# Down products of a feed-forward block by seven block products per pair of chunks instead of eight

## What was changed

For chunks 4 to 17 the down product of a pair of chunks, a 768 x 256 matrix (hidden) times a 256 x 1,024 one (weights), is cut into 2 x 2 blocks (384 tokens, 128 hidden features, 512 outputs) and done by seven block products in place of eight. Each of the seven is 3 token tiles x 3 matmuls of 512 columns. GpSimd makes four sums of weight blocks (`row_sums`) in a group of four ring slots, of which two are loaded; VectorE makes four sums of hidden blocks in PSUM, and the hidden values are kept as seven high and low blocks (`hid7`). VectorE adds each of the 21 product tiles into `y`, three of whose four quarters are held as sums meanwhile (`to_sums`, `from_sums`). The seven products of a pair stand between the gate half and the up half of the next pair. In the gate and up halves the third block product is now added in PSUM onto the first one's bank, after ScalarE has copied the first. The diff, cut to its core:

```diff
-FFN_BLOCKS = ((0, 4), (4, 2), (6, 4), (10, 4), (14, 4), (18, 4))
+FFN_BLOCKS = ((0, 4), (18, 4))
+SEVENS = range(PLAIN, FFN_BLOCKS[1][0], 2)
+FFN_GROUPS = [("columns", 0), ("columns", 2), ("rows", 0)]
+for _c in range(PLAIN, CHUNKS, 2):
+    FFN_GROUPS += [("pair", _c, 0)] + ([("seven", _c - 2)] if _c - 2 in SEVENS else []) + [("pair", _c, 1)]
+FFN_GROUPS.append(("rows", 1))
...
-PAIR_BANKS = ((0, 1, 2), (3, 6, 7))
+PAIR_BANKS = ((0, 1, 0, 2, 1, 2, 0), (3, 4, 3, 6, 4, 6, 7))
+PAIR_OUT = ((0, 0, 1), (4, 1, 0), (5, 0, 0), (6, 1, 1))
+PAIR_STEP = (2, 4, 5, 6)
+HID7 = {"A11": 0, "A22": 1, "S3": 2, "S1": 3, "S2": 4, "A12": 5, "S4": 6}
+ORDER7 = (1, 4, 2, 5, 7, 6, 3)
+BANKS7 = {1: (5, 4, 3), 4: (6, 7, 0), 2: (5, 4, 3), 5: (6, 7, 0), 7: (1, 2, 5), 6: (6, 7, 0), 3: (1, 2, 5)}
+CHAINED7 = (2, 5, 3)
...
+    def sevens(b, c):
+        u, base = UNIT["seven", b, c, 0], len(s.d)
+        s.weights(until=u + 3)
+        for n, (p, t, _) in enumerate(STEPS7):
+            ...
+            if t == 2:
+                s.weights()
...
+                elif kind == "row_sums":
+                    ...
+                    pool.tensor_tensor(t12[:, 0:WIDE], b2[:, 0:WIDE], b1[:, 0:WIDE], ALU.subtract).then_inc(row_sum, 1)
+                    pool.tensor_tensor(b2[:, 0:WIDE], b2[:, WIDE:], b2[:, 0:WIDE], ALU.subtract).then_inc(row_sum, 1)
+                    pool.wait_ge(row_sum, n + 1)
+                    pool.tensor_tensor(t12[:, WIDE:], b2[:, WIDE:], t12[:, 0:WIDE], ALU.subtract).then_inc(row_sum, 1)
+                    pool.wait_ge(row_sum, n + 3)
+                    pool.tensor_tensor(t4[:, 0:WIDE], t12[:, WIDE:], b1[:, WIDE:], ALU.subtract).then_inc(row_sum, 1)
...
             def winograd(b, c, g, i, m):
...
-                if i == 3:
+                if i == 2:
                     pe.wait_ge(pair_first, m + 1)
-                elif i == 5 and g:
-                    pe.wait_ge(pair_done, 4 * (m // 2) + 1)
-                elif i >= 4:
-                    pe.wait_ge(pair_sum, 7 * m + i - 3)
+                elif i in (4, 5):
+                    pe.wait_ge(pair_sum, 6 * m + i - 3)
+                elif i == 6 and g == 0:
+                    pe.wait_ge(gate_done, 4 * no + 1)
...
+            def seven(b, c, n, base):
+                ...
+                if n == 0:
+                    no = work.pairs[b, c, 1] // 2
+                    pe.wait_ge(pair_done, splits_to(no + 1))
+                    pe.wait_ge(gate_done, 4 * (no + 2))
+                if t == 0:
+                    pe.wait_ge(w_split, u + (1 if p == 1 else 4))
+                if BEFORE7[n] is not None:
+                    pe.wait_ge(y_done, base + BEFORE7[n] + 1)
+                mm3(ps[:, bank, :], [hid7[:, i, HID7[a], toks(t)] for i in range(2)], unit(u + unit_, column * WIDE, WIDE),
+                    p not in CHAINED7, True, p in CHAINED7).then_inc(out_full, 1)
...
             def winograd(b, c, g, i, m):            # ScalarE
...
+                elif i == 5:
+                    for name, at_, k in (("S3", 6, 1), ("S1", 5, 3), ("S2", 3, 3)):
+                        act.wait_ge(hid_sum, 4 * seven_no(no) + k)
+                        act.activation(hid7[:, 0, HID7[name], :], ps[:, at_, 0:HALF], ACT.Copy).then_inc(pair_hi, 1)
+                elif i == 6:
+                    act.wait_ge(pair_prod, 4 * no + 4)
+                    copied(3)
+                    act.activation(hid7[:, 0, HID7["A12"], :], bank, ACT.Copy).then_inc(pair_hi, 1)
+                    act.wait_ge(hid_sum, 4 * seven_no(no) + 4)
+                    act.activation(hid7[:, 0, HID7["S4"], :], ps[:, 4, 0:HALF], ACT.Copy).then_inc(pair_hi, 1)
...
             def winograd(b, c, g, i, m):            # VectorE
...
                 elif i == 5:
-                    summed(out_of(2), u_sum)
-                    times_gate(2)
-                    low(1)
+                    summed(bank if g else gates[2], u_sum)
+                    if g:
+                        times_gate(2)
+                        low7("A22", 4) if sevens else low(1)
+                    if g and sevens:
+                        dve.wait_ge(pair_prod, 4 * no + 3)
+                        hid_summed(6, ps[:, 3, 0:HALF], gates[2], ALU.subtract)
+                        hid_summed(5, ps[:, 4, 0:HALF], gates[2], ALU.add)
+                        dve.wait_ge(hid_copied, n_copied + 1)
+                        dve.wait_ge(hid_sum, n_sum + 2)
+                        hid_summed(3, ps[:, 5, 0:HALF], gates[0], ALU.subtract)
                 elif i == 6:
...
+                    summed(bank if g else gates[3], first_p)
+                    if g:
+                        times_gate(3)
...
+                    elif g:
+                        low7("S3", 6)
+                        low7("S1", 5)
+                        low7("S2", 3)
+                        dve.wait_ge(hid_copied, n_copied + 2)
+                        hid_summed(4, ps[:, 3, 0:HALF], gates[3], ALU.subtract)
+                        low7("A12", 7)
+                        low7("S4", 4)
+            def seven(b, c, n, base):
+                ...
+                dve.wait_ge(out_full, base + n + 1)
+                dve.tensor_tensor(dst, dst, ps[:, bank, :], ALU.subtract if taken else ALU.add).then_inc(y_done, 1)
```

More of the change, by code:

```diff
@@ L131, in place_units @@
         else:
[L132 to L141, removed]
+            for what, *at in FFN_GROUPS:
+                if what == "columns":
+                    turn = group([("column", b, at[0] + k, g) for k in range(2) for g in range(2)])
+                elif what == "pair":
+                    SUM_NO[len(SLOT)] = len(SUM_NO)
+                    turn = group([("pair", b, *at, k) for k in range(4)], 2, (0, 2, 3, 1))
+                elif what == "seven":
+                    ROW_SUM_NO[len(SLOT)] = len(ROW_SUM_NO)
+                    turn = group([("seven", b, *at, k) for k in range(4)], 2, (3, 0, 2, 1))
+                else:
+                    c0, n = FFN_BLOCKS[at[0]]
+                    turn = group([("row", b, c, h) for h in range(2) for c in range(c0, c0 + n, 2)])
 place_units()
@@ L149 @@
 for _u in range(UNITS):
-    TASKS += ([("sums", _u)] if _u in SUM_NO else []) + [("split", _u)]
+    TASKS += [("sums", _u)] if _u in SUM_NO else [("row_sums", _u)] if _u in ROW_SUM_NO else []
+    TASKS.append(("split", _u))
 def blocks(b):
@@ L228, in __init__ @@
         self.pairs = {}
+        self.rows_before = []
         self.lat, self.lat_turn = {}, {}
@@ L258, in weights @@
             if until is None:
-                first = max([i for i in SUM_NO if i <= u], default=-9)
-                need = range(u, u + 4) if kind == "sums" else (() if u < first + 4 else (u,))
+                first = max([i for i in (*SUM_NO, *ROW_SUM_NO) if i <= u], default=-9)
+                need = range(u, u + 4) if kind != "split" else (() if u < first + 4 else (u,))
                 if any(before(i) is not None and (before(i) not in self.free_at or self.clock < self.free_at[before(i)]
@@ L313, in products @@
         s.pairs[b, c, g] = m
+        s.rows_before.append((len(s.d), g == 1 and c - 2 in SEVENS))
         for i in range(7):
@@ L322, in products @@
             s.weights()
+    def sevens(b, c):
+        u, base = UNIT["seven", b, c, 0], len(s.d)
+        s.weights(until=u + 3)
+        for n, (p, t, _) in enumerate(STEPS7):
+            s.d[b, "seven", c, n] = base + n
+            s.add(0.69, "seven", b, c, n, base)
+            for k, last in ((3, 5), (0, 8), (2, 17), (1, 20)):
+                if n == last:
+                    s.free(u + k, "out", base + n + 1)
+            if t == 2:
+                s.weights()
     def last_down(b):
@@ L506, in plan @@
             opening(b, first)
[L507 to L511, removed]
+            for what, *at in FFN_GROUPS:
+                if what == "pair":
+                    if tuple(at) == (SEVENS[0] + 2, 0):
+                        s.add(0, "to_sums", b)
+                    if tuple(at) == (SEVENS[-1] + 4, 0):
+                        s.add(0, "from_sums", b)
+                    products(b, *at)
+                elif what == "seven":
+                    sevens(b, *at)
+                elif what == "rows" and at[0] == 0:
                     for h in range(2):
                         for t in range(TILES):
-                            down(b, n, t, h, TILES * h + t)
-                            for k in SUMS_BEHIND.get(8 + TILES * h + t, ()) if n == 0 else ():
+                            down(b, 0, t, h, TILES * h + t)
+                            for k in SUMS_BEHIND.get(8 + TILES * h + t, ()):
                                 s.add(0, "block_sum", b, k)
@@ L696, in trunk @@
         y_gained = over("y_gained", [P, D_MODEL], spot["xn"])
+        hid7 = over("hid7", [P, 2, len(HID7), HALF], spot["hid"], F32R)
         blank = over("blank", [P, 2 * P], spot["hid"])
@@ L816, in sum_group @@
         def sum_group(u):
```

(154 more changed lines are left out.)

104 lines of the change are left out of this document (53 added, 51 removed).

## What the kernel has to compute

```python
D_MODEL = 1024
D_FF = 2816
def swiglu(x, w_gate, w_up, w_down):
    return (jax.nn.silu(x @ w_gate) * (x @ w_up)) @ w_down
def encoder_layer(x, ffn1, mix_pre_g, mixer_fn, mixer_params, mix_post_g, ffn2):
    pre1, wg1, wu1, wd1, post1 = ffn1
    x = x + FFN_RESIDUAL_WEIGHT * rms_norm(swiglu(rms_norm(x, pre1), wg1, wu1, wd1), post1)
    x = x + rms_norm(mixer_fn(rms_norm(x, mix_pre_g), *mixer_params), mix_post_g)
    ...
```

## Baseline

| what | before |
| --- | --- |
| median of 3 runs | 2707.74 us (2707.21 to 2708.25) |
| span of the profiled execution | 2705.6 us |
| TensorE matmul busy | 2659.2 us, 98% |
| VectorE busy | 1400.8 us, 52% |
| ScalarE busy | 951.9 us, 35% |
| GpSimd busy | 1575.1 us, 58% |
| granted TensorE clock | 9 tenths or more in all 40 slices |

### Profiler output for the unedited kernel

How to read it: one execution, slowest core, us unless ns; L and a number is a source line. 1 busy time by engine, 2 the same in 40 slices (tenths; PEclk the granted TensorE clock), 3 DMA queues, 4 the chain that set the end, 5 groups by cost and what they waited for, 6 DMA issues and landing times.

```text
span 2705.6 us, 36753 instructions
## 1 busy us (share of the span) xinstructions
PE 2659.2 (98%) x14476; PEld 2477.3 (92%) x14476; DVE 1400.8 (52%) x2546; ACT 951.9 (35%) x1580; POOL 1575.1 (58%) x852
## 2 busy tenths in 40 slices
PE   8999999999999999999999999999999999999998
PEld 8899999899879899999899999998899798999998
DVE  5643333679866543333764333337766576433335
ACT  4232332444343232232432322244344342323323
POOL 2576866768443585686536865684211325767665
PEclk9999999999999999999999999999999999999999
DMA  3222221323313121222321221241001222222213
GB/s 134 78 71 65 77 83 58 109 96 99 120 55 115 59 77 55 70 78 78 133 86 63 78 78 55 71 140 68 11 23 32 71 85 72 71 71 77 80 55 125
DMA packets 61946, 211.01 MB, mean 78 GB/s; under 512 B 8016, under 2 KB 11600, under 8 KB 61776
## 3 DMA queue, kind: packets, MB, share of 16 engines
q1 hardware_dynamic: 54384, 185.95, 20.8%
q10 hardware_dynamic: 7392, 22.71, 2.2%
HBM read 193.62 MB, written 12.58 MB: 76 GB/s over the span
## 4 chain that ended last, share of the span: by engine, by line
PE 84%; DVE 11%; issue 2%; ACT 1%; POOL 1%; DMA 1%; ACTq 0%; SPq 0%; DVEq 0%; POOLq 0%
PE ps L1109 27%; PE ps L1111 27%; PE ps L1110 27%; DVE raw_sum L1822 2%; DVE sum L1822 1%; DVE y L1829 1%; DVE x L1840 1%; PE ps L1226 1%; PE ps L1383 1%; DVE y L1846 1%; DVE ps L1962 1%; PE ps L1240 1%; DVE pair L1720 1%; POOL pacc L1096 0%; DVE xn L1893 0%
## 5 line engine op out<-in xcount | busy, mean ns | idle before, releaser
L1056 POOL TENSOR_TENSOR w_lo<-w_stage,w_hi 128x1024 fp32r<-128x1024 f32 (+1 forms) x455 | 1018.6, 2267 | 589.7 <-ACT w_hi L1445 583.6
L1109 PE MATMUL ps<-xn,w_hi 128*128 128x384 f32 x1920 | 644.3, 336 | 2.5 <-issue 1.6
L1110 PE MATMUL ps<-xn,w_hi 128*128 128x384 f32 x1920 | 642.5, 335 | 0.0
L1111 PE MATMUL ps<-xn,w_lo 128*128 128x384 f32 x1920 | 642.1, 334 | 0.0
L1445 ACT ACTIVATE w_hi<-w_stage 128x1024 fp32r<-128x1024 f32 (+1 forms) x455 | 436.4, 983 | 98.1 <-POOL w_stage L1067 54.7
L1109 PE MATMUL ps<-w_hi,hid 128*128 128x512 f32 x1056 | 412.7, 391 | 4.9 <-DVE y L1834 3.4
L1111 PE MATMUL ps<-w_hi,hid 128*128 128x512 f32 x1056 | 411.5, 390 | 0.0
L1110 PE MATMUL ps<-w_lo,hid 128*128 128x512 f32 x1056 | 411.3, 390 | 0.0
L1829 DVE TENSOR_TENSOR y<-y,ps 128x512 f32<-128x512 f32 x276 | 188.4, 686 | 343.6 <-PE ps L1111 343.3
L1109 PEld LDWEIGHTS ps<-xn,w_hi 128*128 128x128 f32 x1920 | 360.8, 188 | 5.8 <-issue 5.1
L1110 PEld LDWEIGHTS ps<-xn,w_hi 128*128 128x128 f32 x1920 | 360.8, 188 | 0.8
(11 more groups left out here) (219 smaller groups left out, 3872.1 us busy)
## 6 DMA issues: line engine op xcount, KB each, us to landing
w_stage<-weights SPq DMA_DIRECT2D x311, 512.0 KB, 3.7
x_kept<-x ACTq DMA_DIRECT2D x18, 512.0 KB, 2.6
x<-x_kept ACTq DMA_DIRECT2D x18, 512.0 KB, 7.6
g_pre<-rows SPq DMA_DIRECT2D x7, 512.0 KB, 5.4
spread_w<-spread_in SPq DMA_DIRECT2D x6, 576.0 KB, 6.5
late_spread_w<-spread_in SPq DMA_DIRECT2D x6, 576.0 KB, 6.5
x<-x_in SPq DMA_DIRECT2D x6, 512.0 KB, 8.1
g_post<-rows SPq DMA_DIRECT2D x6, 512.0 KB, 5.5
```

Source lines behind the costliest of these rows:

```text
L1056: pool.tensor_tensor(w_lo[:, s, 0:n], w_stage[:, s, 0:n], w_hi[:, s, 0:n].bitcast(F32), ALU.subtract).then_inc(w_split, 1)
L1109: pe.matmul(out, a[0], m[0], start=start, stop=False)
L1110: pe.matmul(out, a[0], m[1], start=False, stop=False)
L1111: return pe.matmul(out, a[1], m[0], start=False, stop=stop)
```

## Measured

The edit cost 1.3% of the run time.

The changed kernel takes 2741.8 us (median of 4 runs, 2740.28 to 2743.39) against 2707.99 us before (median of 4): ratio 1.0126, 95% interval 1.0112 to 1.0141. It is 34 us slower, within the range given (2688 to 2750) and on the side forecast, 16 us above the value forecast (2726). The profiled execution took 2743.13 us, its span 2741.3 us.

The account below looks back on a forecast made before the run. TensorE, busy without a gap, was taken as the bound where the change acts. 2707.7 - 55.7 (fewer matmuls) + 39 + 39 (two new waits) = 2730, less a few us of waits on y: 2726 us, between 2688 and 2750.

Parts of the forecast that it names:

- the side forecast: Whole kernel: slower by over 0.2%, given a chance of 0.57.
- two waits of 39 us each: On TensorE's path: one before the seven products, one at the next half's third product, each 1.4 us times 28.
- The saving: Down stage: 63 matmuls of 512 columns per pair instead of 72, 1.99 us less, 55.7 us over 28 pairs.
- The wait for all four gates ahead of the seven products: Before the seven products: TensorE waits until all four gates are through Silu, 1.4 us times 28, 39 us.
- The wait of the third product for the copy of the first: Half after an up half: third product waits for ScalarE's copy, 1.1 to 2.0 us, say 1.4, times 28: 39 us.
- GpSimd's third group of weights: GpSimd in each period of some 45 us: a third group of 13.45 us should hide.
- VectorE's 21 additions into `y` per pair: Seven products: additions take 14.4 us beside 13.9 us of TensorE and should hide, as six banks let VectorE lag.
- less a few us of waits on y that fall away: Last term of the sum: waits on y disappear, taking the forecast from 2730 to 2726 us.

## Review

### Why the prediction was right, and where it was off

The change is slower, 2741.8 us against 2708.0, because two waits stand in each of its 28 periods that the order of the steps makes, and they cost more (42 + 35 us) than the saved matmuls give (57 us). At the first, TensorE does not begin the seven down products before VectorE's last sum and ScalarE's last Silu of the gate half just multiplied. At the second, the third block product of the next gate half waits for ScalarE's copy of the first, which stands behind the copy of S4, the last sum of hidden blocks. The runs show it: with TensorE's wait for the gates moved five product tiles later the kernel took 2716.6 us, with ScalarE's copy of S4 moved behind the copy of the next first product 2714.7 us, and with both 2688.2 us, below the kernel before (2707.5 us there).

The forecast was 2726 us, between 2688 and 2750, with a chance of 0.57 that the change is slower. Its mechanism was right: 55.7 us saved, two waits of 39 us each. Saving and waits together were forecast at +22 us and came to +20, with errors of 1 to 4 us in each. The 16 us that are missing come from the places where the periods begin and end, which were taken at a few us less and measured at 15 us more.

Point by point:

- The saving was said to be 9 matmuls of 0.221 us in each of 28 pairs, 55.7 us. The step is 0.227 us (144 matmuls in 32.68 us before, with no gap), so it is 57 us. The 0.221 came from dividing a stretch by the number of its instructions, 66, which counts those that only reach into it.
- The wait for all four gates ahead of the seven products was said to cost 1.4 us, 39 us in all. It cost 1.42 us and 0.08 us in the matmul behind it, 28 times, 42 us in all. The mechanism was as said: last matmul, sum, Silu, next matmul.
- The wait of the third product for the copy of the first was said to cost 1.1 to 2.0 us, with S4's copy done 4.8 to 5.6 us after the end of the up half, and 39 us in all. S4's copy was done 4.8 us after it, the wait was 1.25 us with the matmul behind it, 35 us in all.
- GpSimd's third group of weights and VectorE's 21 additions into `y` per pair were said to hide. They did, but for 2.6 us: TensorE waited in 4 of 28 places for the low part of a weight. The low parts hid behind the gate wait, though: with that moved later, the last low part was late by 0.3 us in most periods and 2.0 us in the first of each block, which took back 17 of the 42 us. The work with which VectorE turns three quarters of `y` into sums at the start of a block (`to_sums`) hid in the same way behind the second wait, and took back 5 us of that one.
- The step that failed is the last term of the sum, "less a few us of waits on y that fall away". The forecast was made from the periods alone, and the beginnings and ends of the four blocks were taken as unchanged or better. They got worse by some 15 us: 4 us where TensorE, ahead of the first pair, now waits for VectorE's last tile of the first down stage to be in `y` (1.22 us to the next matmul where the step was 0.23, in each block), 6 us at the first seven products (VectorE held up by `to_sums`, 3.8 us, and the late low part, 2.6 us), and 7 us in the last down stages, which from their first matmul to their last took 40.0 us where they took 37.8 in three blocks, and 33.1 where it was 32.5 in the last. About 0.6 us of each is at its second product tile, where TensorE waits for a low part of the hidden values; the rest is in waits for VectorE's work at the end of the block. 2.5 us of waits ahead of a down stage that is gone did fall away. Why VectorE is later there was not tried.

The sum with measured terms: -57 + 42 + 35 + 4 + 6 + 7 - 2.5 = +34.5 us, against 35.7 us between the spans and 33.8 us between the medians. The terms come from the steps between the starts of TensorE's matmuls in both traces, those over 0.173 us (384 columns) or 0.227 us (512 columns). The busy row tells less of it: matmuls overlap, and the first 0.17 us of every gap count as busy.

Shown by a run is that each of the two waits costs 25 to 27 us of time that nothing else claims, and 54 us together. Read from the trace, and not isolated by a run, are the 15 us at the blocks' edges and the split of the 42 and 35 us.

That GpSimd's added work (269 us more busy time) sets the pace is ruled out as the main cause: with both waits moved, GpSimd does the same work in periods of 43.9 us where the changed kernel has 46.2.

The idle time before them was no guide to either wait. Before the change ScalarE and VectorE were busy 35% and 52%, and in the period of the changed kernel 17.4 and 28.2 us of 46.2. What counts is the place in the order: ScalarE takes its copies one after another, and a copy that waits for VectorE keeps back the one that TensorE needs, which has been ready for 2.4 us. The Trainium skill says the same of these queues in "PSUM — Partial Sum Buffer", section "Engine vs sequencer instructions": "ScalarE/VectorE/GpSimdE queues are strict FIFO." The traces agree: in the changed kernel the copy of the first product starts 0.39 us after S4's, though it could have gone 2.4 us earlier, and with S4's copy moved behind it, it no longer holds TensorE in any of the 28 places.

### What to carry to other kernels

Where a kernel is bound by TensorE with no gap, a change that saves matmuls is worth what it saves less every new gap, so go through the new order for each engine and ask of each wait of TensorE's what was issued just before its releaser. A wait for results of the step just multiplied costs the whole chain behind it, here 1.5 us; put it at the instruction that reuses the bank, not at the head of the stage. Look at the places where a repeated period begins and ends as well, which here were 15 of 34 us. And expect to get back less than the gap: other waits had hidden behind both, and took back 17 of 42 us and 5 of 35.

### What the runs showed of the hardware

**VectorE and GpSimd.** The two held each other up where VectorE read both inputs from SBUF, which it does where it turns quarters of `y` into sums. Timeline of the changed kernel, VectorE and then GpSimd:

```profile
160.50 1.75 DVE L1985 TENSOR_TENSOR y<-y 128x1536 f32<-128x1536 f32 x1
162.16 2.85 DVE L1986 TENSOR_TENSOR y<-y 128x1536 f32<-128x1536 f32 x1
```

```profile
159.29 1.27 POOL L1144 TENSOR_TENSOR w_stage<-w_stage 128x512 f32<-128x512 f32 x1
160.52 2.88 POOL L1145 TENSOR_TENSOR w_stage<-w_stage 128x512 f32<-128x512 f32 x1
163.37 2.78 POOL L1147 TENSOR_TENSOR w_stage<-w_stage 128x512 f32<-128x512 f32 x1
166.23 1.29 POOL L1149 TENSOR_TENSOR w_stage<-w_stage 128x512 f32<-128x512 f32 x1
```

GpSimd's sum takes 1.27 to 1.29 us alone and 2.88 and 2.78 us beside them; VectorE's second one takes 2.85 us where the first took 1.75. They go in turns: GpSimd's sum of 160.52 ends 1.2 us after VectorE's first has ended (162.25), VectorE's second ends 1.6 us after that sum (163.40), and GpSimd's next 1.1 us after it (165.01). In the Trainium skill, "SBUF — State Buffer", section "Who interferes with whom", the cause is a port pair that VectorE and GpSimd share, "an exclusive lock", and a VectorE instruction with two SBUF inputs contends with a GpSimd instruction that reads SBUF. The trace agrees: one waits until the other's whole instruction has ended. With GpSimd's weight sums left out, the instruction beside VectorE's second one was a low part of 2.4 us, and VectorE's took 3.92 us in place of 2.85. VectorE's additions into `y` that take one input from PSUM took 688 ns in the mean of the 588 of the seven products, where they took 686 before, with GpSimd busy for 67% of the time in place of 58%.

**The granted clock.** In the kernel with GpSimd's sums left out TensorE stood still for 2.1 us 28 times, each time behind a stretch of matmuls in step, and in 13 of them the granted clock fell from 2.4 to 1.2 GHz up to 1.3 us after TensorE had gone on, for 3.4 us, which cost 1.5 to 1.7 us. In the changed kernel no fall followed any of the 56 gaps of 1.2 and 1.4 us. So 0.9 us more of a gap cost 0.9 us in 15 of the 28 places and 2.4 us or more in the other 13.
